# Eight first modulation tiles on TensorE in four column groups of 32, with the condition columns loaded first

### What is the reference?

```python
def post_norm_layer(x, mods, mixer, channel, ln):
    sh1, sc1, g1, sh2, sc2, g2 = mods          # split(SiLU(cond) @ W + b), W is 1024 x 6144
    y, state = mixer(x * (1 + sc1) + sh1)
    x = layer_norm(ALPHA * x + g1 * y, ln[0], ln[1])
    x = layer_norm(ALPHA * x + g2 * channel(x * (1 + sc2) + sh2), ln[2], ln[3])
    return x, state
...
    # layer 0: mLSTM and attention heads in parallel, then SwiGLU
    # layer 1: Mamba-2 mixer, then top-2-of-8 SwiGLU experts
    y_p, state = post_norm_layer(y_p, ada_mods(ctx_vec, aw, ab), mixer_p, channel, ln)
    y_s, _ = post_norm_layer(y_s, ada_mods(c, aw, ab), mixer_s, channel, ln)
```

### Which lines change?

All eight first tiles (2048 columns) go to TensorE through the ring; the four `adaf` tiles, their loads on GpSimd's queue and `ada_first` on VectorE are gone. The stationary operand has 32 columns for each block of 128 features, two conditions and 30 zeros, and the eight blocks of a tile go in turn to four column groups of 32, so that each group sums two blocks into its own 32 rows of the bank. The turn becomes a product with `quads`, a 128 by 2 matrix that adds up the four groups while it transposes. The condition columns are SyncE's first load; consts and pvec come behind the second tile, the masks and x behind the eighth; the spread condition row and the small tables are GpSimd's only loads at the start. ScalarE applies SiLU to the spread condition row after the copies for the turns, and the bf16 masks are cast after the first modulation.

```diff
@@ -115,9 +115,10 @@
 NPV = _at
 
 
-ADA, ADA_PE, ADA_FIRST = 24, 4, 4
+ADA, ADA_PE = 24, 8
+QUAD = 4
 ADA_UP, ADA_TURN = 32, (0, 2, 3, 1)
-ADA_REST = 2 * (ADA - ADA_PE - ADA_FIRST)
+ADA_REST = 2 * (ADA - ADA_PE)
 
 
 STAGES = (
@@ -273,7 +274,7 @@
 
         sm = Region(small[:, :])
         cvec = sm.take(2 * KB).rearrange("p (k v) -> p k v", k=KB)
-        cact = sm.take(2 * KB).rearrange("p (k v) -> p k v", k=KB)
+        quads = sm.take(2)
         gbias = sm.take(1, 32)
         mrow = sm.take(1)
         mprev, mlast, mnew, decay = (sm.take(C) for _ in range(4))
@@ -309,7 +310,6 @@
         fh.at = 2 * D
 
 
-        adaf = [arena[:, RING * SLOT + 2 * D * n:RING * SLOT + 2 * D * (n + 1)] for n in range(ADA_FIRST)]
         ada_z = fh.take(D)
         adaw = [[ada_z, sqT[:, :, :].rearrange("p a b -> p (a b)")[:, 2 * D:3 * D]], [spare[:, 2 * D:3 * D], ada_z]]
         ada_down = [spare[:, 2 * D:3 * D]] + [uT[:, :, :].rearrange("p a b -> p (a b)")[:, D * n:D * (n + 1)]
@@ -360,7 +360,8 @@
         gsd = sm.take(C)
         folds = sm.take(2 * KB).rearrange("p (b g) -> p b g", g=2)
         tabl, marker = sm.take(1), sm.take(1)
-        adarow = zT[0:2, 4:6, 0:256]
+        adarow = zT[:, 4:6, 0:256]
+        cact = zT[:, 0, 0:KB * P // QUAD].rearrange("p (k v) -> p k v", k=KB)
         ra = Region(zT[:, :, :].rearrange("p a b -> p (a b)"))
         rx, rz, ru, rd, rdt, rcum = (ra.take(T) for _ in range(6))
         rda = rz
@@ -477,7 +478,8 @@
             "lower_ready": ("exp_ready", 3 * H_ATT + HA),
             "psilu_ready": ("attT_act", H_ATT), "phT_hi": ("kmT_ready", C), "xp_hi": ("qm_ready", 4),
             "part_ready": ("hT_act", C), "closing_ready": ("h_moments_act", 4), "xrow2_in": ("misc_in", 16 * 7),
-            "rows_lo": ("cb_ready", NG), "rows2_hi": ("b_ready", C),
+            "rows_lo": ("cb_ready", NG), "rows2_hi": ("b_ready", C), "stored": ("cvec_in", 16),
+            "om_ready": ("first_ready", 2),
         }
 
         def S(name):
@@ -562,10 +564,7 @@
 
         @block.sync
         def _(sp):
-            sp.dma_start(cons[:, :], i["consts"]).then_inc(S("consts_in"), 16)
-            sp.dma_start(pvec[:, :], i["pvec"]).then_inc(S("consts_in"), 16)
-            sp.dma_start(masks, i["masks"]).then_inc(S("consts_in"), 16)
-            sp.dma_start(cvec, i["cvec"]).then_inc(S("consts_in"), 16)
+            sp.dma_start(cvec, i["cvec"]).then_inc(S("cvec_in"), 16)
 
             def load(name, width, t, k):
                 g = FIRST[name] + t
@@ -580,6 +579,9 @@
                     if first + t >= RING:
                         sp.wait_ge(*tile_done(first + t - RING))
                     load(name, width, t, t)
+                    if (name, t) == ("ada0a", 1):
+                        sp.dma_start(cons[:, :], i["consts"]).then_inc(S("consts_in"), 16)
+                        sp.dma_start(pvec[:, :], i["pvec"]).then_inc(S("consts_in"), 16)
                 loops = (n - head) // RING
                 if loops:
                     with sp.Fori(0, loops) as it:
@@ -594,6 +596,7 @@
             for name, *_ in STAGES:
                 stream(name)
                 if name == "ada0a":
+                    sp.dma_start(masks, i["masks"]).then_inc(S("x_in"), 16)
                     sp.dma_start(xT[:, :, :], i["xT"]).then_inc(S("x_in"), 16)
 
             def load_expert(e, s, j):
...
@@ -660,8 +663,6 @@
                         ada_tile(layer, it * 2 + (b + 2), b)
 
             gp.dma_start(crow[0], i["cond"].partition_broadcast(P)).then_inc(S("cond_in"), 16)
-            for n in range(ADA_FIRST):
-                gp.dma_start(adaf[n], i["w_adaf0"][n]).then_inc(S(f"ada_in{n}"), 16)
             step(nc.gpsimd.memset(zeros, 0.0))
 
             gp.dma_start(gbias, i["gate_b"]).then_inc(S("misc_in"), 16)
@@ -894,14 +895,17 @@
                                              bias=mod(layer, 3 * half, b, grp), scale=mod(layer, 3 * half + 1, b, grp))
                 k.then_inc(S("u_ready"), 1)
 
-            act.wait_ge(S("consts_in"), 64)
-            nc.scalar.activation(cact, cvec, ACT.Silu).then_inc(S("cact_ready"), 1)
+            act.wait_ge(S("cvec_in"), 16)
+            act.wait_ge(S("first_ready"), 1)
+            nc.scalar.activation(cact[:, :, 0:2], cvec, ACT.Silu).then_inc(S("cact_ready"), 1)
+            for t in range(ADA_PE):
+                act.wait_ge(S("ada_mm"), t + 1)
+                if t >= 2:
+                    act.wait_ge(S("tr_mm"), t - 1)
+                nc.scalar.activation(adarow[:, t % 2, :], ps[:, 6 + t % 2, 0:256], ACT.Copy) \
+                    .then_inc(S("cact_ready"), 1)
             act.wait_ge(S("cond_in"), 16)
             nc.scalar.activation(crow[0], crow[0], ACT.Silu).then_inc(S("cond_ready"), 1)
-            for t in range(ADA_PE):
-                act.wait_ge(S("ada_mm"), t + 1)
-                nc.scalar.activation(adarow[:, t % 2, :], ps[0:2, 6 + t % 2, 0:256], ACT.Copy) \
-                    .then_inc(S("cact_ready"), 1)
 
             act.wait_ge(S("gate_mm"), 1)
             act.wait_ge(S("misc_in"), 16 * 7)
@@ -1531,13 +1535,6 @@
                         step(k)
                 return k
 
-            def ada_first():
-
-                for n in range(ADA_FIRST):
-                    v.wait_ge(S(f"ada_in{n}"), 16)
-                    for blk in range(2):
-                        step(ada_block(0, adaf[n][:, blk * D:(blk + 1) * D], 4 * (ADA_PE + n) + 2 * blk))
-
             ada_n = 0
 
             def ada_rest(n):
@@ -1545,34 +1542,33 @@
                 nonlocal ada_n
                 for _ in range(n):
                     b = ada_n % 2
-                    v.wait_ge(S(f"ada_in{b}"), 16 * (ada_n // 2 + 2))
-                    k = ada_block(0, adaw[0][b], 4 * (ADA_PE + ADA_FIRST) + 2 * ada_n)
+                    v.wait_ge(S(f"ada_in{b}"), 16 * (ada_n // 2 + 1))
+                    k = ada_block(0, adaw[0][b], 4 * ADA_PE + 2 * ada_n)
                     ada_n += 1
                     step.done(k, S("ada_used"), ada_n)
 
             def ada1_block(it, per, n):
 
                 b = n % 2
-                v.wait_ge(S(f"ada_in{b}"), it * (8 * per) + 8 * (ADA_REST + 2) + 16 * (n // 2 + 1))
+                v.wait_ge(S(f"ada_in{b}"), it * (8 * per) + 8 * ADA_REST + 16 * (n // 2 + 1))
                 k = ada_block(1, adaw[1][b], it * (2 * per) + (96 + 2 * n))
                 step.done(k, S("ada_used"), it * per + (ADA_REST + n + 1))
 
             def ada1_down(n):
 
                 b = ADA_TURN[n % 4]
-                base = 8 * (ADA_REST + ADA_UP + 2) if b < 2 else 16 * (b < ADA_FIRST)
+                base = 8 * (ADA_REST + ADA_UP) if b < 2 else 0
                 v.wait_ge(S(f"ada_in{b}"), base + 16 * ((n - ADA_UP) // 4 + 1))
                 step.done(ada_block(1, ada_down[b], 96 + 2 * n), S("ada_used"), ADA_REST + n + 1)
 
             def modulations(layer, b0, b1, count):
 
-                for lo, hi, src in ((b0, 2 * ADA_PE, ps[:, 5, :]), (2 * ADA_PE, b1, mods)) \
-                        if layer == 0 and b0 == 0 else ((b0, b1, mods),):
-                    c0, c1 = layer * 96 + 2 * lo, layer * 96 + 2 * hi
-                    bias = pvec[:, PV[f"adab{layer}"][0] + lo:PV[f"adab{layer}"][0] + hi]
-                    step(V.tensor_tensor(mods[:, c0:c1].rearrange("p (b g) -> p b g", g=2),
-                                         src[:, c0:c1].rearrange("p (b g) -> p b g", g=2),
-                                         wide(bias, 2, 2), ALU.add))
+                src = ps[:, 5, :] if (layer, b0) == (0, 0) else mods
+                c0, c1 = layer * 96 + 2 * b0, layer * 96 + 2 * b1
+                bias = pvec[:, PV[f"adab{layer}"][0] + b0:PV[f"adab{layer}"][0] + b1]
+                step(V.tensor_tensor(mods[:, c0:c1].rearrange("p (b g) -> p b g", g=2),
+                                     src[:, c0:c1].rearrange("p (b g) -> p b g", g=2),
+                                     wide(bias, 2, 2), ALU.add))
                 for s in (2 * KB, 8 * KB):
                     if 2 * b0 <= s < 2 * b1:
                         s += layer * 96
@@ -1672,23 +1668,25 @@
                     low(KB - 1)
 
 
+            step.done(V.memset(cact, 0.0), S("first_ready"), 1)
             step(V.memset(onesf[:, :], 1.0))
             step(V.memset(epsc, EPS))
             step(V.memset(onesm[:, :], 1.0 / D))
-            v.wait_ge(S("consts_in"), 64)
-            step(V.tensor_copy(maskb16[:, :, :], masks))
+            v.wait_ge(S("consts_in"), 32)
+            step.done(V.tensor_reduce(quads, ident.rearrange("p (q r) -> p r q", q=QUAD)[:, 0:2, :], X, ALU.add),
+                      S("first_ready"), 2)
             twins = ident.rearrange("p (e w h) -> p e w h", e=2, w=2)
             step(V.tensor_tensor(sel2[:, :].rearrange("p (e h) -> p e h", e=2), twins[:, :, 0, :], twins[:, :, 1, :],
                                  ALU.add))
-            step.done(V.tensor_copy(identb16[:, :], ident), S("b16_ready"), 1)
-
-            v.wait_ge(S("cond_ready"), 1)
```

(26 more changed lines are left out.)

### What does the profiler show before the change?

How to read it: one execution, slowest core, us unless ns; L and a number is a source line. 1 busy time by engine, 2 the same in 40 slices (tenths; PEclk the granted TensorE clock), 3 DMA queues, 4 the chain that set the end, 5 groups by cost and what they waited for, 6 DMA issues and landing times.

```text
span 1439.4 us, 21723 instructions
## 1 busy us (share of the span) xinstructions
PE 1385.4 (96%) x8140; PEld 1249.2 (87%) x8140; DVE 1162.5 (81%) x1621; ACT 729.2 (51%) x1098; POOL 307.4 (21%) x401
## 2 busy tenths in 40 slices
PE   4999999999999999999999989989999999999996
PEld 1668877599999999899877769969999999999995
DVE  5878889778888797798767886389888888888896
ACT  1132335363333222744467773266677666776763
POOL 1301102720001110300289830531000110110004
PEclk9999999999999999999999989999999999999998
DMA  9634535446656752332322212339988998999861
GB/s 371 244 120 157 181 118 157 148 164 227 222 204 231 268 214 93 116 114 100 127 101 81 80 45 107 134 146 342 344 319 320 307 328 318 320 386 328 325 231 45
DMA packets 44302, 294.44 MB, mean 205 GB/s; under 512 B 5392, under 2 KB 5792, under 8 KB 21168
## 3 DMA queue, kind: packets, MB, share of 16 engines
q1 hardware_dynamic: 26496, 226.98, 42.8%
q0 software_dynamic: 17280, 64.63, 12.9%
q10 hardware_dynamic: 432, 1.57, 0.3%
HBM read 281.75 MB, written 11.41 MB: 204 GB/s over the span
## 4 chain that ended last, share of the span: by engine, by line
PE 80%; DVE 11%; ACT 3%; POOL 2%; issue 2%; DMA 1%; DVEq 0%; SPq 0%; ACTq 0%; POOLq 0%
PE ps L3082 47%; PE ps L2825 6%; PE ps L3504 4%; PE ps L3505 4%; PE ps L3030 3%; DVE arena_r L2334 2%; PE ps L3529 2%; PE ps L3530 2%; DVE arena L1528 2%; PE ps L2848 1%; POOL zT L776 1%; POOL arena L788 1%; PE ps L3254 1%; DMA small<-in_cvec 1%; PE ps L2899 1%
## 5 line engine op out<-in xcount | busy, mean ns | idle before, releaser
L2334 DVE TENSOR_TENSOR arena_r<-arena,arena_r 128x2816 fp32r<-128x2816 f32 x96 | 295.8, 3088 | 42.3 <-ACT arena_r L1306 41.5
L3082 PE MATMUL ps<-sqT_r,arena_r 128*128 128x384 f32 x963 | 258.6, 340 | 0.7 <-DVE uT_r L1975 0.5
L1306 ACT ACTIVATE arena_r<-arena 128x2816 fp32r<-128x2816 f32 x96 | 245.3, 2555 | 24.7 <-PE ps L3530 14.2
L3082 PE MATMUL ps<-arena_r,uT_r 128*128 128x352 f32 (+2 forms) x636 | 203.3, 320 | 0.0
L3082 PEld LDWEIGHTS ps<-sqT_r,arena_r 128*128 128x128 f32 x963 | 176.0, 188 | 1.9 <-issue 1.1
L3082 PE MATMUL ps<-arena_r,arena_r 128*128 128x384 f32 x848 | 158.8, 339 | 0.8 <-DVE arena_r L2182 0.8
L3082 PE MATMUL ps<-arena_r,zT_r 128*128 128x352 f32 x640 | 155.4, 325 | 0.1
L3082 PE MATMUL ps<-uT_r,arena_r 128*128 128x384 f32 x448 | 151.7, 339 | 0.0
L3082 PEld LDWEIGHTS ps<-arena_r,arena_r 128*128 128x128 f32 x848 | 148.4, 189 | 3.1 <-DVE arena_r L2182 1.2
L3082 PEld LDWEIGHTS ps<-arena_r,uT_r 128*128 128x128 f32 x636 | 119.6, 188 | 4.4
L3505 PE MATMUL ps<-arena_r,arena_r 128*128 128x352 f32 x384 | 123.1, 322 | 0.0
(11 more groups left out here) (532 smaller groups left out, 2754.4 us busy)
## 6 DMA issues: line engine op xcount, KB each, us to landing
arena<-in_w_moe SPq DMA_DIRECT2D x96, 1408.0 KB, 8.2
arena<-in_w_up SPq DMA_DIRECT2D x22, 1024.0 KB, 4.8
zT<-in_w_adav POOLq DMA_DIRECT2D x32, 512.0 KB, 4.9
arena<-in_w_xbc SPq DMA_DIRECT2D x12, 1024.0 KB, 4.8
arena<-in_w_down SPq DMA_DIRECT2D x8, 1408.0 KB, 7.0
spare<-in_w_adav POOLq DMA_DIRECT2D x20, 512.0 KB, 4.8
sqT<-in_w_adav POOLq DMA_DIRECT2D x16, 512.0 KB, 3.8
arena<-in_w_z SPq DMA_DIRECT2D x8, 1024.0 KB, 4.7
```

The costliest lines, as they stand in the source:

```text
L1306: nc.scalar.activation(whi[s % PAIRS], slot(s % MRING), ACT.Copy) \
L2334: V.tensor_tensor(wlo[s % PAIRS], slot(s % MRING), whi[s % PAIRS].bitcast(F32), ALU.subtract) \
L3082: m = M.matmul(out, a, b, start=first and n == 0, stop=last and n == 2)
```

### How long did it take before?

| what | value |
|---|---|
| time, median of 3 (lowest to highest) | 1440.28 us (1439.65 to 1441.17) |
| the profiled execution: span | 1439.4 us |
| TensorE matmul busy | 1385.4 us, 96% |
| TensorE weight load busy | 1249.2 us, 87% |
| VectorE busy | 1162.5 us, 81% |
| ScalarE busy | 729.2 us, 51% |
| GpSimd busy | 307.4 us, 21% |
| moved by the transfers | 294.44 MB, mean 205 GB/s |

### Did it help?

New time over old: 1.0051, so slower.

The changed kernel takes 1448.8 us, the median of four runs (1446.3 to 1449.95), against 1440.13 us before: a ratio of 1.0051, 95% interval 1.0039 to 1.0063. It is slower by about 0.5%, 7.3 us; the two medians by themselves lie 8.7 us apart, 0.60%, which is inside the interval. The profiled execution took 1449.95 us, the longest of the four, with a span of 1448.1 us against 1439.4 us.

What follows compares the result with a forecast made beforehand. Three chains, VectorE's products, TensorE's tiles and x's transfer, bound the start; afterwards x was to set it. 1440.28 us, less 1.7 for earlier modulation, plus 0.2 for the gate, gave about 1438.8 us, range 1435.6 to 1441.8.

Steps and rivals of the forecast that it cites:

- Everything later hangs on the modulated input and shifts along: Behind the first modulation: all later work moves with its start, forecast near 35.5 us instead of 37.17 us, 1.7 us earlier.
- x lands near 35.4 us if the queue never runs dry: Transfers before modulation: same bytes, x still last, landing near 35.4 us by estimate, with ring slots about three tiles ahead.
- moved 415 GB/s from 5 us on: Opening transfers of the kernel before: engines read as full from about 5 us on, near 415 GB/s.
- TensorE takes about 2 us a tile and is out soon after x: First eight tiles: with overlapping column groups, about 2 us a tile instead of 3.62 us, the last out soon after x.
- the overlap: TensorE's tile matmuls: column groups were assumed to overlap as row halves do, where two of 0.48 us start 0.13 us apart.
- The 0.2 us taken back for a slower gate: Gate's matmuls: they may start at a lower clock after a thinner stream of work, adding about 0.2 us.
- The way to the slower side that was named: First tiles: column groups run one after another, modulation starts near 41 us, about 1444 us in all; slower had chance 0.12.

### Why was the prediction wrong?

**The main cause.** The change moves the cast of the masks to bf16 from VectorE's idle start to the place right behind the first modulation. There GpSimd is scaling x, and the cast takes 8.04 us instead of 0.29 us. With GpSimd held back until the cast was done it took 0.29 us at that very place, so it is GpSimd's work that holds it. In the kernel before, moving the cast alone made it slower by 0.24% (interval 0.14 to 0.34%), 3.5 us. In the changed kernel, moving it back ahead of the modulation brought the ratio to the kernel before from 1.0051 down to 1.0027. That is about half of the 0.51%. The Trainium skill, SBUF — State Buffer, "Who interferes with whom", says that VectorE and GpSimd share a pair of ports, that a VectorE instruction which needs the pair, as a cast can, and a GpSimd instruction contend for it, and that the one that issues first holds it to its end while the other is blocked. The trace agrees for the cast, which began 0.11 us after GpSimd's scaling and ended 0.16 us after it. The other half hangs on TensorE, which worked at the lower of its two clock levels on the eight tiles and let modulation start late: with the cast moved back and TensorE kept busy by added matmuls as well, the ratio was 1.0005, so the two together make up the loss. How a start about a microsecond late comes to cost its half is only in part shown, as said at the end.

**"Everything later hangs on the modulated input and shifts along": this is the step that failed.** The forecast followed TensorE and the transfers up to the modulation and took the rest as a fixed tail. Modulation started 2.9 us later than forecast (38.37 against 35.5 us), which by that step makes about 1441.7 us; the other 7 us of the 1448.8 us are lost behind it. But behind the modulation VectorE has a chain of its own: eight products with modulation tiles, the gates' scans, the normed queries and keys, and these end in the turns (transposes) of the queries that the attention scores wait for. TensorE's projections were 0.8 us late in the changed kernel, VectorE's chain 5.6 us, and the turns for the scores 3.7 us: TensorE waited 1.81 us for a ScalarE copy that was itself held up by VectorE, and 0.72 us for VectorE. The diff shows the moved cast, and the forecast had no term for it, nor for GpSimd's 7.99 us of scaling beside it.

**That x lands near 35.4 us if the queue never runs dry: missed.** x landed at 36.9 us. No bytes had gone, as said, but the transfers fell to 187 to 325 GB/s between 10 and 13.75 us, where the kernel before moved about 420. The consts, the biases and GpSimd's small tables were under way at that time; whether their small rows are the reason was not tried. Nor had the kernel before moved 415 GB/s from 5 us on, as was read: it moved 270 to 362 GB/s until 8.75 us and reached 412 only then.

**That TensorE takes about 2 us a tile and is out soon after x: the overlap held, the size was off.** The four column groups do work side by side: sixteen matmul instructions take 1.93 us, although one of 256 columns takes 0.43 us at this clock when they follow one another, as the first ones of the kernel before do (16 x 0.43 = 6.9 us in a row). The Trainium skill, TensorEngine Tiling (Array Packing), "Key Properties", says that tiles of the array can load weights and multiply in parallel; the trace agrees with these 1.93 us. But the turn of a tile's result into columns adds 0.88 us, now two products with a full stationary block of 128 columns, and all of it ran at the lower clock, 2.81 us a tile against the 2.5 us that a tile's transfer takes. So TensorE, done at 37.7 us, and not x set the start: 38.37 us, where 35.5 us was forecast. With added matmuls that kept TensorE busy a tile's own work took 1.07 us and the turn 0.50 us, TensorE was done 1.6 us ahead of x, and the kernel came to within 0.05% (interval -0.06 to 0.16%) of the one before, with the cast moved ahead as well. The 0.2 us taken back for a slower gate had no row behind it and went the other way: the gate's sixteen matmuls took 6.91 us after the change and 7.35 us before.

**The way to the slower side that was named did not happen.** It had the column groups working one after another, modulation near 41 us and about 1444 us in all. The kernel became slower by another way, and by more.

**What came on top.** The late VectorE chain also meets waits that were not there. A modulation tile that it needs is transferred beside a weight tile of SyncE's ring and comes 2.4 us late, at 65 us; the kernel before with only the cast moved shows the same wait, 2.65 us. In the mLSTM scan VectorE waits 2.27 us for another such tile instead of 0.45 us, and TensorE then waits 3.02 us for VectorE instead of 1.18 us. TensorE's granted clock falls (0.66 from 215 to 225 us), and the delay grows from 3.9 to 8.8 us between 196 and 246 us: 1.8 us by the wait and 3.0 us at the lower clock. With four added matmuls in that wait the clock stayed at 1.00 and the ratio was 1.0037 instead of 1.0051, about 2 us, with intervals that overlap. A start of modulation 1.27 us late, made alone in the kernel before, cost 0.04% (interval -0.05 to 0.13%): there a late start shifts the rest and no more.

**What stays open.** With the cast moved ahead the changed kernel still lost 0.27% (interval 0.13 to 0.40%) on a start 1.6 us late, which as a plain shift is 0.11%. A fall of the clock in the scan in some of its runs would fit, as their times spread from 1443.2 to 1449.2 us, but the one execution profiled, at 1443.48 us, had none. The kernel with GpSimd held back points the same way: its ten runs lie at 1442.0 to 1444.3 and at 1447.5 to 1451.0 us, and the one profiled, from the upper group, had the fall. That the groups differ by it is argued, not shown. Why the modulation tile asked for at 203 us, when the kernel had been 3.9 us behind for some time, took 5.7 us instead of 3.9 us was not followed further.

The forecast was 1438.8 us, 1435.6 to 1441.8 us, with 0.12 for slower; measured were 1448.8 us.

### What carries over to other kernels?

A small operation that moves on an engine with slack has to be priced at its new neighbours: look up what the engine that can block it is doing at that time, and which chain waits behind it, before calling it free. When a change frees an engine and fills another, follow every chain behind the point where they meet, not the one that was critical before. Matmuls packed side by side can leave TensorE at its lower clock, as here (1.93 us a tile, and 1.07 us with matmuls added between tiles); which clock it has is read from the durations of its instructions, and the gain is counted at that clock.

### What did the runs show of the hardware that was not expected?

- Two kinds of VectorE's work met GpSimd's scaling differently. The cast of the masks (256 elements a partition, 0.29 us alone) ended 0.16 us after GpSimd's 7.99 us instruction. A product of two fp32 inputs that started while GpSimd was at it ended 0.65 us before GpSimd did, in the kernel before (45.56 + 5.87 = 51.43 us against 44.09 + 7.99 = 52.08 us) and likewise with the cast moved ahead (53.03 against 53.67 us). Alone it takes 1.23 us.
- It goes both ways. With GpSimd held back until the cast was done, a product had started 0.15 us before GpSimd's scaling: the product took its usual 1.23 us and GpSimd's instruction 8.89 us instead of 7.99.
- The granted clock read 1.00 in all windows of the changed kernel up to 38 us, while the tiles' matmuls took 1.93 us there and 1.07 us with TensorE kept busy. In that stretch the durations, not the clock column, show the level.
- In the changed kernel TensorE counted as busy all the time from 20 to 35 us in the windows and its matmuls still did not speed up, with four column groups at work at a time. In the kernel before, matmuls with a stationary operand of two columns, one after another, had gone from 0.43 us to 0.23 us each within the first two tiles.
